# A two-layer decoder trunk on one core: the relative-position bias diagonals are stored to DRAM as 128 copies, and the start-up loads are put in another order

**Profile.** The page is one execution under the profiler, slowest core; times in us unless marked ns, Lnnn a source line. Parts: engine busy times, 40 slices in busy tenths (PEclk is TensorE's granted clock), DMA queues, the critical chain, the costliest instruction groups (busy, mean ns, idle before and its releaser), DMA issues.

```text
span 1545.2 us, 21417 instructions
## 1 busy us (share of the span) xinstructions
PE 1489.6 (96%) x7817; PEld 1264.6 (82%) x7817; DVE 1176.6 (76%) x1000; ACT 954.3 (62%) x820; POOL 11.1 (1%) x20
## 2 busy tenths in 40 slices
PE   6998999998998999999999999999999999999986
PEld 6968999987996888788888888878878888878865
DVE  5665454466548888888888888888888888878885
ACT  4444433345445677677677677767767767757772
POOL 1000000000000000000000000000000000000000
PEclk9999999999999999999999999999999999999998
DMA  9644556563453999899899899999989989989960
GB/s 328 220 153 142 190 170 197 181 200 127 161 164 111 340 375 357 315 376 370 297 375 375 307 365 371 339 323 379 367 312 376 371 300 371 376 294 331 378 232 28
DMA packets 203582, 438.20 MB, mean 284 GB/s; under 512 B 7001, under 2 KB 48997, under 8 KB 203550
## 3 DMA queue, kind: packets, MB, share of 16 engines
q1 hardware_dynamic: 201184, 429.94, 77.7%
q0 software_dynamic: 1984, 6.88, 1.3%
q10 hardware_dynamic: 382, 0.93, 0.2%
HBM read 436.65 MB, written 1.07 MB: 283 GB/s over the span
## 4 chain that ended last, share of the span: by engine, by line
PE 92%; DVE 4%; ACT 2%; issue 1%; DMA 0%; ACTq 0%; DVEq 0%
PE bank L655 60%; PE bank L978 19%; PE bank L849 4%; PE bank L949 2%; PE bank L939 2%; PE bank L989 2%; DVE w_lo L1034 1%; PE bank L717 1%; ACT xn L413 1%; ACT w_hi L396 1%; DVE xn L1050 1%; PE bank L996 0%; PE bank L730 0%; PE bank L755 0%; DMA rel<-in_consts 0%
## 5 line engine op out<-in xcount | busy, mean ns | idle before, releaser
L1034 DVE TENSOR_TENSOR w_lo<-raw,w_hi 128x2048 fp32r<-128x2048 f32 x406 | 930.2, 2292 | 283.5 <-ACT w_hi L396 282.1
L396 ACT ACTIVATE w_hi<-raw 128x2048 fp32r<-128x2048 f32 x406 | 778.6, 1918 | 323.0 <-PE bank L655 215.8
L655 PE MATMUL bank<-w_lo,x_hi 128*128 128x512 f32 (+2 forms) x1040 | 403.7, 388 | 4.9 <-issue 2.9
L655 PE MATMUL bank<-w_hi,x_hi 128*128 128x512 f32 (+2 forms) x1040 | 397.7, 382 | 0.0
L655 PE MATMUL bank<-w_hi,x_lo 128*128 128x512 f32 (+2 forms) x1040 | 396.9, 382 | 0.0
L655 PEld LDWEIGHTS bank<-w_lo,x_hi 128*128 128x128 f32 x1040 | 196.4, 189 | 41.6 <-issue 4.3
L655 PEld LDWEIGHTS bank<-w_hi,x_hi 128*128 128x128 f32 x1040 | 196.1, 189 | 38.4
L655 PEld LDWEIGHTS bank<-w_hi,x_lo 128*128 128x128 f32 x1040 | 196.4, 189 | 35.9
L655 PE MATMUL bank<-x_lo,w_hi 128*128 128x256 f32 x616 | 176.8, 287 | 1.7 <-DVE x_lo L1059 1.7
L978 PE MATMUL bank<-w_lo,m_hi 128*128 128x512 f32 x448 | 175.1, 391 | 1.9 <-DVE m_lo L1327 1.9
L655 PE MATMUL bank<-x_hi,w_lo 128*128 128x256 f32 x616 | 175.4, 285 | 0.0
(11 more groups left out here) (191 smaller groups left out, 1071.1 us busy)
## 6 DMA issues: line engine op xcount, KB each, us to landing
raw<-in_o_exp_gate SPq DMA_DIRECT2D x112, 1024.0 KB, 5.2
raw<-in_o_exp_up SPq DMA_DIRECT2D x112, 1024.0 KB, 5.3
raw<-in_o_exp_down SPq DMA_DIRECT2D x112, 1024.0 KB, 4.9
raw<-in_o_w_qkv SPq DMA_DIRECT2D x12, 1024.0 KB, 5.1
raw<-in_e_ffn_gate SPq DMA_DIRECT2D x11, 1024.0 KB, 5.4
raw<-in_e_ffn_up SPq DMA_DIRECT2D x11, 1024.0 KB, 5.3
raw<-in_e_ffn_down SPq DMA_DIRECT2D x11, 1024.0 KB, 4.8
raw<-in_e_w_in SPq DMA_DIRECT2D x9, 1024.0 KB, 16.8
```

The costliest lines, as they stand in the source:

```text
L396: act.activation(w_hi[:, slot % SPLIT], raw[:, slot], ACT.Copy).then_inc(hi_made, 1)
L655: mm = pe.matmul(dst, stat_hl[a], mov_hl[b], start=start and i == 0, stop=stop and i == 2)
L1034: ve.tensor_tensor(w_lo[:, slot % SPLIT], raw[:, slot], w_hi[:, slot % SPLIT], ALU.subtract).then_inc(lo_made, 1)
```

**Starting point.**

- runs: 1547.04 us median of 3 (1545.86 to 1547.47)
- profiled execution: 1547.04 us, its span 1545.2 us
- TensorE matmul busy: 1489.6 us, 96% of the span
- VectorE busy: 1176.6 us, 76%
- ScalarE busy: 954.3 us, 62%
- GpSimd (POOL) busy: 11.1 us, 1%
- chain that ended last: TensorE 92%, VectorE 4%, ScalarE 2%
- DMA: 438.20 MB, mean 284 GB/s

**Computes.**

```python
# layer 0: RMSNorm -> one projection, split into a gated short convolution and a
# sliding-window attention (8 heads, window 128) -> output projection; SwiGLU; embedding
# layer 1: RMSNorm -> block-sparse attention (here: plain causal, 8 heads) -> projection;
# top-2-of-8 expert SwiGLU; embedding. Then the final RMSNorm.
diff = q_pos - k_pos
bias = rel_bias[t5_bucket(diff)]              # 32 buckets, one table for both layers
logits = where(valid, q @ k.T * scale + bias, -inf)   # valid: causal, layer 0 also diff < 128
probs = softmax(logits)
```

**Patch.**

- The one-hot table is built for the reversed distance, so VectorE reads `bias` forward.
- `diag_scratch` becomes `(2, HEADS, P, DIAGS)`: for each layer and head 128 copies of the 384 diagonals, 1,572,864 bytes for a layer. Each layer is stored by one DMA whose source is the 8 partitions of `diag`, each row read 128 times. Partition q then loads from copy q, shifted by its index, so that no two rows of the load overlap.
- There are two stores with a semaphore each. `load_bias(0)` waits for the first; the second is issued behind `load_bias(0)`.
- SP waits for the first store between the load of tile 2 and the load of tile 3.
- TensorE's matmuls of the diagonals move behind the transposes of `norm(0)`; their copies move from VectorE to ScalarE, behind the split of tile 2. ScalarE's wait ahead of the first `probT` copy is now for the second store.
- POOL issues `oh`, `rel`, the ones and all aux loads at its start; ScalarE issues only the first gain and then `cst`.

```diff
-    dist = np.arange(DIAGS) - (P - 1)
+    dist = 2 * P - 1 - np.arange(DIAGS)
...
-    diag_dram = nc.dram_tensor("diag_scratch", (HEADS, 2 * DIAGS), F32, kind="Internal").ap()
+    diag_dram = nc.dram_tensor("diag_scratch", (2, HEADS, P, DIAGS), F32, kind="Internal").ap()
...
             load(KV_T, cols_of(w_in, 4 * SC, 2 * P))
+            sp.wait_ge(diag_stored[0], 16)
             for i in range(2):
                 for part, first in enumerate((SC, 2 * SC, 0)):
                     load(CONV_T + 3 * i + part, cols_of(w_in, first + i * 2 * P, 2 * P))
...
-            def load_bias(layer):
-
-                for col, n in ((0, 2 * P), (2 * P, P)):
-                    pool.dma_start(bias[:, :, col:col + n],
-                                   bass.AP(tensor=diag_dram.tensor, offset=layer * DIAGS,
-                                           ap=[[1, P], [2 * DIAGS, HEADS], [1, n]])).then_inc(bias_loaded[layer], 16)
-
-            pool.wait_ge(diag_copied, 2)
-            pool.dma_start(diag_dram, diag).then_inc(diag_stored, 16)
-            pool.wait_ge(diag_stored, 16)
-            load_bias(0)
+            pool.dma_start(oh, onehots).then_inc(diag_in_loaded, 16)
+            pool.dma_start(rel[0:BUCKETS, :], rel_bias).then_inc(diag_in_loaded, 16)
+            pool.dma_start(rel[BUCKETS:BUCKETS + 1, :], consts[0:1, C_ONES:C_ONES + HEADS]).then_inc(diag_in_loaded, 16)
             pool.dma_start(sink[:, :], ...)
-            pool.dma_start(taps, ...)
             pool.dma_start(p_raw[:, 0], ...)
             pool.dma_start(p_raw[:, 1], ...)
+            pool.dma_start(taps, ...)
             pool.dma_start(r_raw[:, :, :], ...)
             load_gain(1)
+            def store_diagonals(layer):
+                pool.dma_start(diag_dram[layer], diag[:, layer * DIAGS:(layer + 1) * DIAGS].unsqueeze(1)
+                               .broadcast_to((HEADS, P, DIAGS))).then_inc(diag_stored[layer], 16)
+
+            def load_bias(layer):
+                pool.wait_ge(diag_stored[layer], 16)
+
+                for first, col, n in ((P, 0, P), (0, P, 2 * P)):
+                    pool.dma_start(bias[:, :, col:col + n],
+                                   bass.AP(tensor=diag_dram.tensor, offset=layer * HEADS * P * DIAGS + P - 1 + first,
+                                           ap=[[DIAGS - 1, P], [P * DIAGS, HEADS], [1, n]])).then_inc(bias_loaded[layer], 16)
+
+            pool.wait_ge(diag_copied, 2)
+            store_diagonals(0)
+            load_bias(0)
+            store_diagonals(1)
...
         def _(act):
-            act.dma_start(oh, onehots).then_inc(diag_in_loaded, 16)
-            act.dma_start(rel[0:BUCKETS, :], rel_bias).then_inc(diag_in_loaded, 16)
-            act.dma_start(rel[BUCKETS:BUCKETS + 1, :], consts[0:1, C_ONES:C_ONES + HEADS]).then_inc(diag_in_loaded, 16)
-            act.dma_start(cst[:, :], consts).then_inc(cst_loaded, 16)
             act.dma_start(gain[:, 0], ...)
+            act.dma_start(cst[:, :], consts).then_inc(cst_loaded, 16)
...
                     if hd == 0:
-                        act.wait_ge(diag_stored, 16)
+                        act.wait_ge(diag_stored[1], 16)
...
             split(KV_T)
+
+            for l in range(2):
+                act.wait_ge(diag_ready, l + 1)
+                act.activation(diag[:, l * DIAGS:(l + 1) * DIAGS], bank[2 + l][0:HEADS, 0:DIAGS], ACT.Copy).then_inc(diag_copied, 1)
...
+            pe.wait_ge(cst_loaded, 16)
+            norm(0)
+
             pe.wait_ge(diag_in_loaded, 48)
             for l in range(2):
                 pe.matmul(bank[2 + l][0:HEADS, 0:DIAGS], rel[:, :], oh[:, l * DIAGS:(l + 1) * DIAGS],
                           start=True, stop=True).then_inc(diag_ready, 1)
 
-            pe.wait_ge(cst_loaded, 16)
-            norm(0)
...
-                    link(ve.scalar_tensor_tensor(..., in1=bias[:, hd, ::-1],
+                    link(ve.scalar_tensor_tensor(..., in1=bias[:, hd],
...
-            for l in range(2):
-                ve.wait_ge(diag_ready, l + 1)
-                ve.tensor_copy(diag[:, l * DIAGS:(l + 1) * DIAGS], bank[2 + l][0:HEADS, 0:DIAGS]).then_inc(diag_copied, 1)
```

More of the change, by code:

```diff
@@ L181, in trunk @@
         diag_ready, diag_copied = sem("diag_ready"), sem("diag_copied")
-        diag_stored = sem("diag_stored")
+        diag_stored = [sem("diag_stored0"), sem("diag_stored1")]
         bias_loaded = [sem("bias_loaded0"), sem("bias_loaded1")]
@@ L366, in _ @@
-            pool.wait_ge(diag_stored, 16)
-            load_bias(0)
+            pool.dma_start(oh, onehots).then_inc(diag_in_loaded, 16)
+            pool.dma_start(rel[0:BUCKETS, :], rel_bias).then_inc(diag_in_loaded, 16)
+            pool.dma_start(rel[BUCKETS:BUCKETS + 1, :], consts[0:1, C_ONES:C_ONES + HEADS]).then_inc(diag_in_loaded, 16)
             pool.dma_start(sink[:, :], bass.AP(tensor=e_sinks.tensor, offset=0, ap=[[0, P], [1, HEADS]])).then_inc(aux_loaded, 16)
-            pool.dma_start(taps, e_conv_w[0].rearrange("k (c q) -> (k c) q", q=P)).then_inc(aux_loaded, 16)
@@ L370, in _ @@
             pool.dma_start(p_raw[:, 0], p[0, 0].rearrange("(t q) n -> q t n", q=P)).then_inc(aux_loaded, 16)
             pool.dma_start(p_raw[:, 1], p[1, 0].rearrange("(t q) n -> q t n", q=P)).then_inc(aux_loaded, 16)
+            pool.dma_start(taps, e_conv_w[0].rearrange("k (c q) -> (k c) q", q=P)).then_inc(aux_loaded, 16)
             pool.dma_start(r_raw[:, :, :], o_router[0].rearrange("(c q) e -> q c e", q=P)).then_inc(aux_loaded, 16)
             load_gain(1)
+            def store_diagonals(layer):
+                pool.dma_start(diag_dram[layer], diag[:, layer * DIAGS:(layer + 1) * DIAGS].unsqueeze(1)
+                               .broadcast_to((HEADS, P, DIAGS))).then_inc(diag_stored[layer], 16)
@@ L1078, in maxima @@
                         ve.wait_ge(bias_loaded[layer], 32)
-                    link(ve.scalar_tensor_tensor(out=s, in0=bank[4 + a % 2][:, 0:DIAGS], scalar=scale, in1=bias[:, hd, ::-1],
+                    link(ve.scalar_tensor_tensor(out=s, in0=bank[4 + a % 2][:, 0:DIAGS], scalar=scale, in1=bias[:, hd],
                                                  op0=ALU.mult, op1=ALU.add))
```

**Effect.** Change in run time: +4.3%.

The changed kernel takes 1612.04 us (median of 4, 1611.25 to 1616.22) against 1546.62 us (median of 4, 1545.86 to 1547.47): a ratio of 1.0426, 95% interval 1.0411 to 1.0441, 65.4 us slower. The profiled execution has a span of 1610.3 us, 65.1 more than before. The forecast was 1604 us.

The account below looks back on a forecast made before the run. TensorE, busy 96%, bounds the kernel, so early delays reach the end: 55.6 us from slow stores delaying weights, 1.6 for the clock, about 0 for the start; 1547 + 57 = 1604 us, range 1562 to 1622.

Parts of the forecast that it names:

- T: Duration of one store from 8 partitions: taken as 28 us, between 10.2 and 51; outside 25 to 32 would be wrong.
- packets of another size than 3 KB: Sign of being wrong: the weights' share beside the second store hangs on its packet number, 64 of 3 KB per engine.
- The copies: Diagonals' copies on ScalarE behind tile 2's split: end at 23.4 us (bounds 21 and 25), free; 1 us if at 25.
- The share of the weights: Weight loads beside bias load and second store: 0.4 MB ahead, 0.4 MB beside the bias, then one tile's worth, packet for packet.
- 37.9 + 2T: Forecast end of the second store in us: 26.2 + T + 2.5 + 5.7 + T + 3.5.
- 46.3 + 2T: Forecast start of the scores in us, 8.4 us behind the second store's end; 102.3 with T = 28, against 46.74 before.
- The start: TensorE's first tile, delayed by aux loads beside tile 0: +0.5 us, from -0.7 to +2.5, hidden under the waits.
- The clock: TensorE coming out of an idle stretch once more: some 17 matmuls at the lower clock level, +1.6 us.
- The forward reading: VectorE's addition reading forward instead of reversed: 0.55 us for 384 columns either way, worth nothing.
- B: Rival: the store is slow but does not hold the weights back; scores start at 73.5, 1575 us; chance 0.23.
- C: Rival: the store goes at the rate of 8 engines, T = 10.2; 1568 us; chance 0.22.
- D: Rival: the store is spread over all 16 engines at 345 GB/s, 4.6 us; 1545 to 1550 us; chance 0.06.

**Why the prediction was right, and where it was off.**

*The mechanism* was right in the main: the store from 8 partitions, SP's wait that spends the lead of the weight loads, and the second store that lets the weights through packet for packet. Two of the prediction's own signs of being wrong came true all the same, a T outside 25 to 32 and packets of another size than 3 KB; both are below. Each part of the mechanism has a run of its own above: spreading the rows takes 30, 42 and 51 us off, dropping the wait 24, dropping the second store 26, and 1:1 packets are seen directly from 80 us on.

*The duration T* was mis-sized: 28 us taken, some 33 measured (35.45 from issue to landing, less 2.0 to 2.4 for the first packet). It was taken between 10.2 and 51 from rows that could show neither end; no row singled out 28, and that it came so near is luck as far as the rows go. This is nearly the whole miss: it counts twice, so 10 us, and 1604 came out 8 us low.

*The copies* on ScalarE ended at 23.37, forecast 23.4, and SP was free at 59.13, forecast 54, late by the error of T.

*The share of the weights* was wrong twice, and the errors cancelled. The packets hold three rows of 1.5 KB and not two, so 1,572,864 bytes are 341 packets, 43 for each engine and not 64, and only 43 weight packets pass between them. Against that, the weights got 1.60 MB from 60 to 70 us, where I had 0.8 MB up to the second store. 0.77 MB of it (751 packets) came before q0 had any packet, and from 63 to 70 us 829 packets of q1 stand beside 390 of q0, two for one and not one for one:

```profile
q1 hardware_dynamic: 1580, 1.60, 53.8%
q0 software_dynamic: 390, 1.53, 46.8%
```

Another 1.12 MB came in the first 6 us of the second store, before the one-for-one stretch. So tile 3 came earlier than forecast (64.6, not 70). Tile 5 came later (105.4, not 99), since T was longer. In total the second store ended at 103.1 (61.19 + 41.9 to landing), where 37.9 + 2T with T = 33 gives 103.9, and the scores started at 110.98, where 46.3 + 2T gives 112.3.

*The start:* TensorE's first tile at 20.67 against 18.20, at the end of the range given (2.5 us) and not +0.5: tile 0 was split at 15.02, not 13.0. As forecast it goes under the waits; only the runs without the slow store show it. That it was the aux loads alone is not so: with them held back, the gain ahead of `cst` still delayed x by 1.5 us.

*The clock* was put at 1.6 us. The scores and tile 4 ran at the lower level and took 3.1 us more than before (tile 4: 7.68 against 5.97 us); later 2.2 us came back, 1.5 of them because in the kernel before seven of 12 matmuls of the output projection ran at the lower level (granted clock 0.72 from 92 to 98 us), and in the changed one none did (1.00 from 161 to 165 us). These are the rows of the kernel before and of the changed one, from the chains:

```profile
93.94 4.44 PE bank L655 x12
```

```profile
161.18 2.96 PE bank L667 x12
```

So 64.2 at the scores, 67.3 at tile 8's split (129.16 against 61.83), 65.1 at the end. *The forward reading* changed nothing, 0.55 us each time.

*The rivals:* B (1575 us) fell by the one-for-one packets, though its sign, q1 at 150 GB/s or more beside the second store, held for the first 7 us of it. C (the 8 engines' rate) did not occur, but is what the store does with its rows on 0, 4 to 28: 1569.8 us, where C had 1568. D is the run with 128 rows: 1560.8 us where D had 1545 to 1550, because tile 5 was split at 51.22 us and not at 46.

Open: why rows 0 to 7 give 24 and not 27 GB/s for each port as the Trainium skill counts them, why q1 got two packets for one beside the bias load, and how much of the 1.5 us at x is the gain's size and how much its place.

**What to carry to other kernels.**

A store whose source lies on few partitions can be slow in a way that its size does not tell, and here it slowed the loads of another queue with it; spread its rows over all partitions, or keep it short, and do not issue it before it is needed. A wait put into the queue that prefetches costs its length once the lead is spent, and the requests that it held back then start together with whatever else waited for the same thing. Before work is moved later, ask which loads are queued behind its result: here they cost 5 us by themselves.

**What the runs showed of the hardware.**

- Eight partitions fed a store at 48, 100 or 207 GB/s depending only on which partitions they were; 128 at 371 GB/s.
- A POOL-issued store took 48% to 51% of 16 engines for 8 source rows, whatever its rate, and 101% for 128.
- Beside packets of 0.74 us, a queue of 1 KB packets got one packet for one, 10 GB/s.
- Twelve 512-column matmuls took 4.44 us in the kernel before and 2.96 us in the changed one, at the same place of the program, and 2.96 to 5.29 us in the other runs; what tipped it there no run tells.
